# Reordering the work inside the attention slots of a one-core decoder layer

**Profile.** How to read it: one execution, slowest core, us unless ns; L and a number is a source line. 1 busy time by engine, 2 the same in 40 slices (tenths; PEclk the granted TensorE clock), 3 DMA queues, 4 the chain that set the end, 5 groups by cost and what they waited for, 6 DMA issues and landing times.

```text
span 3194.8 us, 54045 instructions
## 1 busy us (share of the span) xinstructions
PE 3009.3 (94%) x21026; PEld 2777.8 (87%) x21026; DVE 2007.6 (63%) x2971; ACT 1361.9 (43%) x1825; POOL 252.0 (8%) x294
## 2 busy tenths in 40 slices
PE   5999998998868999999899999999999999999999
PEld 4899998866767998999899999999999887787777
DVE  4445886654323334643579986777774777787776
ACT  3343332344233333333334445777773443444444
POOL 1000001001000000100011101111100011011110
PEclk8999999989889999999999999999999999999999
DMA  4467778335654996867587878888887889999895
GB/s 163 164 224 279 275 266 207 116 114 182 232 208 159 392 369 255 310 241 260 193 296 272 280 280 289 309 331 307 328 315 265 310 331 334 335 339 331 329 329 186
DMA packets 227188, 854.95 MB, mean 268 GB/s; under 512 B 24768, under 2 KB 47312, under 8 KB 205104
## 3 DMA queue, kind: packets, MB, share of 16 engines
q1 hardware_dynamic: 182336, 563.68, 50.5%
q0 software_dynamic: 27088, 246.09, 21.6%
q10 hardware_dynamic: 17568, 42.48, 3.5%
HBM read 800.44 MB, written 139.26 MB: 294 GB/s over the span
## 4 chain that ended last, share of the span: by engine, by line
PE 75%; DMA 11%; DVE 8%; ACT 3%; issue 2%; DVEq 1%; SPq 0%; ACTq 0%; POOL 0%
PE ps L1546 19%; PE ps L1547 19%; PE ps L1548 19%; DMA raw<-in_v_rows 8%; PE ps L2028 3%; PE ps L2030 3%; PE ps L2029 3%; DVE w_lo L929 3%; PE ps L1993 2%; ACT w_hi L627 2%; DMA kv<-in_k_units 2%; DMA raw<-in_w_proj 1%; PE ps L1646 1%; PE ps L1718 1%; PE ps L1581 1%
## 5 line engine op out<-in xcount | busy, mean ns | idle before, releaser
L929 DVE TENSOR_TENSOR w_lo<-raw,w_hi 128x1024 fp32r<-128x1024 f32 x864 | 1057.4, 1225 | 950.7 <-ACT w_hi L627 944.3
L627 ACT ACTIVATE w_hi<-raw 128x1024 fp32r<-128x1024 f32 x864 | 912.2, 1058 | 1455.4 <-PE ps L1548 1077.8
L1546 PE MATMUL ps<-xs_hi,w_hi 128*128 128x320 f32 (+1 forms) x4672 | 1409.9, 302 | 46.2 <-ACT hb L669 12.4
L1547 PE MATMUL ps<-xs_lo,w_hi 128*128 128x320 f32 (+1 forms) x4672 | 1393.8, 298 | 0.0
L1548 PE MATMUL ps<-xs_hi,w_lo 128*128 128x320 f32 (+1 forms) x4672 | 1393.0, 298 | 0.0
L1546 PEld LDWEIGHTS ps<-xs_hi,w_hi 128*128 128x128 f32 x4672 | 893.0, 191 | 65.6 <-issue 44.2
L1547 PEld LDWEIGHTS ps<-xs_lo,w_hi 128*128 128x128 f32 x4672 | 893.3, 191 | 1.1
L1548 PEld LDWEIGHTS ps<-xs_hi,w_lo 128*128 128x128 f32 x4672 | 892.5, 191 | 0.0
L2028 PE MATMUL ps<-w_hi,cf_hi 128*128 128x512 f32 x1024 | 402.9, 393 | 15.8 <-DVE cf_lo L1499 15.8
L2030 PE MATMUL ps<-w_hi,cf_lo 128*128 128x512 f32 x1024 | 403.5, 394 | 0.0
L2029 PE MATMUL ps<-w_lo,cf_hi 128*128 128x512 f32 x1024 | 403.0, 394 | 0.0
(11 more groups left out here) (295 smaller groups left out, 1888.1 us busy)
## 6 DMA issues: line engine op xcount, KB each, us to landing
raw<-in_w_u SPq DMA_DIRECT2D x256, 512.0 KB, 4.6
raw<-in_v_rows SPq DMA_DIRECT2D x256, 512.0 KB, 6.9
raw<-in_w_gate_oproj SPq DMA_DIRECT2D x136, 512.0 KB, 5.9
raw<-in_w_proj SPq DMA_DIRECT2D x120, 512.0 KB, 4.9
o_sw_k<-in_sw_k POOLq DMA_DIRECT2D x32, 1020.0 KB, 7.5
o_sw_v<-in_sw_v POOLq DMA_DIRECT2D x32, 1020.0 KB, 7.3
kv<-in_k_units SPq DMA_DIRECT2D x104, 256.0 KB, 7.1
kv<-in_v_units SPq DMA_DIRECT2D x104, 256.0 KB, 7.1
```

What stands on the lines that cost most here:

```text
L627: A(w_hi[:, s, :], raw[:, s, :], ACT.Copy).then_inc(hi_done, 1)
L929: TT(w_lo[:, s, :], raw[:, s, :], w_hi[:, s, :].bitcast(F32), ALU.subtract).then_inc(lo_done, 1)
L1546: pe.matmul(out, a_hi, b_hi, start=start, stop=False)
L1547: pe.matmul(out, a_hi, b_lo, start=False, stop=False)
```

**Starting point.**

- time, median of 3: 3199.36 us (3197.07 to 3203.57)
- profiled execution: 3196.39 us, span 3194.8 us
- TensorE matmul busy: 3009.3 us (94%)
- VectorE busy: 2007.6 us (63%)
- ScalarE busy: 1361.9 us (43%)
- mean granted clock of TensorE: 0.971
- chain that ended last: PE 75%, DMA 11%, DVE 8%, ACT 3%

**Task.**

```python
hcat = rmsnorm(x, norm1_g) @ w_in              # conv | window q,k,v | memory q | 3 gates of 2048
conv_out = conv_branch(...)                    # 1024 -> 2048
sw_out  = sw_prompt or sw_sample(...) @ w_sw_o # 3 groups x 4 heads; the sample group reads its state
mem_out = memory_attend(qm, mem_k, mem_v) @ w_mem_o   # 4 heads, 256 memory tokens
gates = sigmoid(h_gate)
merged = gates[0]*conv_out + gates[1]*sw_out + gates[2]*mem_out
h = x + merged @ w_out
y = h + peer_ffn(rmsnorm(h, norm2_g))          # 128 x 128 experts
```

**Change tried.** In each slot TensorE now takes the scores first, then the first half of the gate, the mixing of the head whose probabilities were transposed in the slot before, the sample transposes, half of the state tiles, the second half of the gate, the rest of the state tiles, and at the end the transposes of this slot's own head. Before, the order was gate, transposes, state tiles, mixing, scores. VectorE takes the softmax ahead of its two splits. ScalarE takes copies and the window's exponentials ahead of its first split, the memory's ahead of its second. The sample group's softmax moves from slots 4 and 11 to slots 5 and 12.

```diff
--- before.py
+++ after.py
@@ -95,7 +95,7 @@
 SLOT_N = 3 * KT - NORM_G
 KV_SLOTS = 8
 NEW = G * 4 * NS
-W_SLOT, M_SLOT, S_SCORED, S_TURN = 0, 9, (4, 11), (6, 13)
+W_SLOT, M_SLOT, S_SCORED, S_TURN = 0, 9, (5, 12), (6, 13)
 KM_SLOT, N_TURN, N_BACK, S_BACK = 16, (20, 24), (28, 32), (23, 34)
 
 
@@ -668,10 +668,11 @@
                     split_hi(n + (2 * j + 5))
                     act.copy(tile_view(hb, i * 2 + j), ps[:, j, 0:NT]).then_inc(bank_free, 1)
 
-            def gate(t, per=0, i=None):
+            def gate(t, per=0, i=None, ahead=True):
 
                 n = Place(GATE0 + 2 * t, *([(2 * per, i)] if per else []))
-                split_hi(n + 4)
+                if ahead:
+                    split_hi(n + 4)
                 split_hi(n + 5)
                 if t >= 2:
 
@@ -785,15 +786,16 @@
                 e.then_inc(n_exped, 1)
 
             for s in range(SLOT_N):
-                gate(NORM_G + s)
                 if s < 2 * HG and s % 2:
                     window_copy(s // 2)
                 if M_SLOT < s <= M_SLOT + MH:
                     memory_copy(s - M_SLOT - 1)
                 if s < 2 * HG and s % 2 == 0:
                     window_exp(s // 2)
+                split_hi(Place(GATE0 + 2 * (NORM_G + s) + 4))
                 if M_SLOT <= s < M_SLOT + MH:
                     memory_exp(s - M_SLOT)
+                gate(NORM_G + s, ahead=False)
                 if s in S_SCORED:
                     sample_exp(S_SCORED.index(s))
                 if s in (KM_SLOT + 3, KM_SLOT + 7):
@@ -1248,29 +1250,31 @@
             set_new()
             set_z(0)
             for s in range(SLOT_N):
-                gate(NORM_G + s)
-                if s in S_TURN:
-                    sample_copy(S_TURN.index(s))
-                if s in S_BACK:
-                    sample_keep(S_BACK.index(s))
-                if s in N_TURN:
-                    sample_memory_copy(N_TURN.index(s))
-                if s in N_BACK:
-                    sample_memory_keep(N_BACK.index(s))
-                if s + 1 < SLOT_N:
-                    for n in BATCHES_AT[s + 1]:
-                        if n:
-                            set_z(n)
+                n = Place(GATE0 + 2 * (NORM_G + s))
+                if s < 2 * HG and s % 2 == 0:
+                    window_softmax(s // 2)
+                if M_SLOT <= s < M_SLOT + MH:
+                    memory_softmax(s - M_SLOT)
+                split_lo(n + 4)
                 if s < 2 * HG and s % 2:
                     window_keep(s // 2)
                 if M_SLOT < s <= M_SLOT + MH:
                     memory_keep(s - M_SLOT - 1)
-                if s < 2 * HG and s % 2 == 0:
-                    window_softmax(s // 2)
-                if M_SLOT <= s < M_SLOT + MH:
-                    memory_softmax(s - M_SLOT)
+                if s in S_TURN:
+                    sample_copy(S_TURN.index(s))
+                if s in N_TURN:
+                    sample_memory_copy(N_TURN.index(s))
+                split_lo(n + 5)
+                if s in S_BACK:
+                    sample_keep(S_BACK.index(s))
+                if s in N_BACK:
+                    sample_memory_keep(N_BACK.index(s))
                 if s in S_SCORED:
                     sample_max(S_SCORED.index(s))
+                if s + 1 < SLOT_N:
+                    for m in BATCHES_AT[s + 1]:
+                        if m:
+                            set_z(m)
                 if s in (KM_SLOT + 3, KM_SLOT + 7):
                     sample_memory_max((s - KM_SLOT) // 4)
                 if s + 1 in S_BACK:
@@ -1559,10 +1563,11 @@
             def split_done(n):
                 pe.wait_ge(lo_done, n.value(plus=1))
 
-            def project(n, tile, bank, hi, lo, cols=NT, second_half=None):
-
-                pe.wait_ge(bank_free, tile.value(plus=1))
-                for half in range(2):
+            def project(n, tile, bank, hi, lo, cols=NT, second_half=None, halves=(0, 1)):
+
+                if 0 in halves:
+                    pe.wait_ge(bank_free, tile.value(plus=1))
+                for half in halves:
                     split_done(n + half)
                     if half and second_half:
                         pe.wait_ge(*second_half)
@@ -1613,10 +1618,10 @@
                 for j in range(2):
                     project(Place(PROJ0 + 4 * CT + 2 * j, (4, i)), Place(PROJ_T + 2 * CT + j, (2, i)), j, xs_hi, xs_lo)
 
-            def gate(t, per=0, i=None):
+            def gate(t, per=0, i=None, halves=(0, 1)):
 
                 project(Place(GATE0 + 2 * t, *([(2 * per, i)] if per else [])),
-                        Place(GATE_T + t, *([(per, i)] if per else [])), t % 2, xs_hi, xs_lo)
+                        Place(GATE_T + t, *([(per, i)] if per else [])), t % 2, xs_hi, xs_lo, halves=halves)
 
 
             pe.wait_ge(conv_done, CT // 2)
@@ -1854,31 +1859,35 @@
 
             new_scores()
             for s in range(SLOT_N):
-                gate(NORM_G + s)
+                early = (len(UNITS_AT[s]) + 1) // 2
+                if s < 2 * HG and s % 2 == 0:
+                    window_scores(s // 2)
+                if M_SLOT <= s < M_SLOT + MH:
+                    memory_scores(s - M_SLOT)
+                gate(NORM_G + s, halves=(0,))
                 if s < 2 * HG and s % 2:
-                    window_turn(s // 2)
+                    window_mix(s // 2)
                 if M_SLOT < s <= M_SLOT + MH:
-                    memory_turn(s - M_SLOT - 1)
+                    memory_mix(s - M_SLOT - 1)
                 if s in S_TURN:
                     sample_turn(S_TURN.index(s))
                 if s in N_TURN:
                     sample_memory_turn(N_TURN.index(s))
+                for m in UNITS_AT[s][:early]:
+                    unit(m)
+                gate(NORM_G + s, halves=(1,))
                 if s in S_BACK:
                     sample_turn_back(S_BACK.index(s))
                 if s in N_BACK:
                     sample_memory_back(N_BACK.index(s))
-                for m in UNITS_AT[s]:
+                for m in UNITS_AT[s][early:]:
                     unit(m)
                 if KM_SLOT <= s < KM_SLOT + 2 * NB:
                     sample_memory(s - KM_SLOT)
-                if s < 2 * HG and s % 2:
-                    window_mix(s // 2)
-                if M_SLOT < s <= M_SLOT + MH:
-                    memory_mix(s - M_SLOT - 1)
                 if s < 2 * HG and s % 2 == 0:
-                    window_scores(s // 2)
+                    window_turn(s // 2)
                 if M_SLOT <= s < M_SLOT + MH:
-                    memory_scores(s - M_SLOT)
+                    memory_turn(s - M_SLOT)
 
 
             pe.wait_ge(bank_free, taken(GATE_T + 3 * KT - 1))
```

**Outcome.** New time over old: 0.9913, so faster.

The changed kernel took 3171.56 us (median of 4, 3164.16 to 3174.62), the kernel before 3198.22 us (median of 4). The ratio is 0.9913, with a 95% interval of 0.9894 to 0.9931: 0.87% faster, or some 27 us. The profiled execution took 3164.16 us, the fastest of the four, with a span of 3162.6 us against 3194.8, so the two traces differ by 32.2 us, a little more than the medians do.

A forecast was written before the change was run, and what follows sets the result against it. TensorE was taken to set the pace in the 36 attention slots and later stages. Gains of 18 + 3 + 2 less 4 made 19 us at most, taken as 15 for bandwidth: 3184 us, likely between 3168 and 3199.

The forecast's parts named there:

- The state tiles: TensorE's waits for state tiles, 560 to 1120 us: about 18 of 30.3 us back, eight buffers refilling behind a half gate.
- The sample group's softmax: Slots 5 and 12 and the next: 8 to 10 us of wait in each, only about 3 of 21.2 us back.
- the fourth group of transposes: Sample group's fourth transpose, after its softmax: also waits for a VectorE copy standing behind a softmax and a split.
- every head's mixing find its copy made: Attention slots: window and memory mixing find their copies made, because softmax has a whole slot; no separate size given.
- The clock: TensorE's granted clock: fewer gaps should keep it up, an estimated gain of 2 us.
- the sample-memory transposes: The two sample-memory transposes lose half a gate of cover: a charge of 4 us in all.
- The cut: Gain of 19 us at most taken as 15, some of the state tiles' wait staying for bandwidth.
- The reverse case: Tiles stay transfer-bound, none of 30.3 us back, sample chains cost more than old waits: about 3207 us; slower 0.12.

**Why the prediction was right on the time, and short by almost half on the gain.**

**The main cause.** The change gains where TensorE had waited in the attention slots, and it takes two parts that do little alone. With softmax early and mixing late but all state tiles (the sample group's 256 KB transfers, on which TensorE does its small matmuls) in one burst, the kernel took 0.9973 of the time before; with the tiles in two bursts around half a gate and nothing else, 0.9965; with both, 0.9913. In the traces slots 0 to 14, where window and memory heads have their softmax, shrink by 9.7 us, 10.7 us and 37.2 us. TensorE's idle time there was 55.9 us before, 47.5 and 48.0 us with one part, and 27.5 us with both (each the stretch's length less TensorE's busy time). The bursts take the wait for k tiles from 30.3 to 11.1 us, but alone they lay bare the softmax, whose waits at the mixing and the sample's transposes grow from 23.5 us (12.2, 9.0 and 2.3) to 35.2 us (19.3, 13.6 and 2.3). Early softmax and later mixing take those to 14.3 us (7.5, 5.5 and 1.3), but alone leave 31.7 us of waiting for tiles. A run with the sample group's softmax back in its old slots kept the gain (0.9896), so that move is no part of the cause.

**The state tiles: right.** The prediction expected 18 of 30.3 us back because eight buffers would refill behind a half gate; 18.7 came back, and the run with all tiles in one burst shows that the two bursts did it. What stayed lies about where it was expected, 5.2 us in slot 0 and 5.8 in slot 8, where the prompt's memory keys and values begin to load; that these loads cause the second was not tested. The Trainium skill says in "Perfetto Trace Analysis", under Optimization Strategy, that a gap that repeats on the engine that should be saturated can mean too few buffers for the next tile. No run here changed the number of buffers, and the trace shows another way out: with the same eight the wait fell from 30.3 us in 28 pieces to 11.6 us in 6 once no more than six tiles came in a row.

**The sample group's softmax: mis-sized.** The prediction put 8 to 10 us of wait on each of this group's two chains (scores, softmax, transposes, once for each half of the sequences) and gave back only about 3 us of 21.2. They cost 6.8 us (5.5 and 1.3) and 7.5 us, so that 6.9 us came back, or with the old waits for VectorE's copies counted (2.3 us, which the prediction left out) 9.2 of 23.5. Of the reasons it gave for its charge, the fourth group of transposes in slot 6 did wait for VectorE's copy, but for 1.3 us only: much of the softmax that stands ahead of that copy ran while ScalarE was still at the sample's exponentials (VectorE began it at 871.87 us, and the exponentials last from 871.99 to 875.83). The place of the second wait was wrong. The prediction had every head's mixing find its copy made and the wait at the sample's transposes; in slot 13 a memory head's mixing waited the 7.5 us, because ScalarE made its copy only behind the sample's exponentials, from 979.97 us on.

**The clock: mis-sized.** The prediction gave 2 us for fewer gaps. The busy time of slots 0 to 14 fell by 8.9 us for the same matmuls. The kernel before has nine pieces with a granted clock of 0.50 or 0.51 in these slots, and the changed one four, which begin in or just behind its waits in slots 0, 6, 8 and 13. The sum of the nine (length, busy time of PE and the other engines), the first of the four, and the sum of the four:

```profile
sum 58.20, PE 42.04 PEld 31.94 DVE 6.14 ACT 11.69 POOL 0.00; mean PE 4.67 PEld 3.55 DVE 0.68 ACT 1.30 POOL 0.00
...
791.80:802.10 10.30, 7.12 (x56) 4.94 (x57) 1.94 (x3) 0.52 (x1) 0.00 (x0) 0.50 1.04 386
...
sum 37.50, PE 25.43 PEld 20.08 DVE 9.10 ACT 10.39 POOL 0.00; mean PE 6.36 PEld 5.02 DVE 2.27 ACT 2.60 POOL 0.00
```

TensorE is busy at the low level for 16.6 us less. At half the clock that is worth an estimated 8.3 us, nearly all of the 8.9. A gate's half that starts at the low level shows the price. TensorE in slot 0 of the changed kernel:

```profile
801.46 0.47 PE L1551 MATMUL ps<-xs_lo,w_hi 128*128 128x320 f32 x1
801.73 0.47 PE L1552 MATMUL ps<-xs_hi,w_lo 128*128 128x320 f32 x1
...
802.77 0.31 PE L1552 MATMUL ps<-xs_hi,w_lo 128*128 128x320 f32 x1
802.91 0.31 PE L1550 MATMUL ps<-xs_hi,w_hi 128*128 128x320 f32 x1
```

Matmuls start 0.27 us apart at 1.2 GHz, up to 802.1 us, and 0.14 to 0.15 us apart at 2.4 GHz behind it, so the waits at which the clock fell were paid for again in the matmuls that followed. The Trainium skill, in "TensorE: Matmul & The Clock Gate" under Back-to-back issue gap, has, for an isolated matmul, columns over 1.2 GHz as the cold gap and columns over 2.4 GHz plus 2.5 ns as the warm one. For 320 columns that would be 267 and 136 ns, an estimate from that page. The trace agrees for the cold gap; the warm one measures 147 ns here (6.45 us over the 44 gaps of one gate, from 1105.85 to 1112.30 us in the kernel before), with a weight load for each matmul.

**A cost that was missed, and one overcharged.** The 4 us that the prediction charged for the sample-memory transposes turned into 1.0 us of waiting. But slots 15 to 35 grew by 6.7 us, which no term held. The runs place it: with the bursts alone these slots take 201.97 us, with all of the change but one burst 197.41, against 196.73 before. So it comes with the second burst: it is the price of going back and forth between the gate's matmuls and the tiles'. One slot of the kernel before, with the gate's 48 matmuls, then 48 of the tiles:

```profile
1105.30 0.41 PE L1546 MATMUL ps<-xs_hi,w_hi 128*128 128x320 f32 x1
...
1112.54 1.50 PE L1718 MATMUL ps<-kv,z 128*8 128x128 f32 x48
1113.85 0.40 PE L1723 MATMUL ps<-vnew,pTs 96*8 96x128 f32 x8
```

and the like slot of the changed kernel, with 24 and 24 twice over:

```profile
1069.18 0.42 PE L1550 MATMUL ps<-xs_hi,w_hi 128*128 128x320 f32 x1
...
1072.90 0.84 PE L1723 MATMUL ps<-kv,z 128*8 128x128 f32 x24
1073.67 0.42 PE L1550 MATMUL ps<-xs_hi,w_hi 128*128 128x320 f32 x1
...
1077.38 0.84 PE L1723 MATMUL ps<-kv,z 128*8 128x128 f32 x24
1078.04 0.40 PE L1728 MATMUL ps<-vnew,pTs 96*8 96x128 f32 x8
```

From the first to the last row the old slot takes 8.55 us and the new one 8.86: 0.31 us for one more switch there and back, and some 20 slots with tiles make about 6 us of it, an estimate. The extra time lies at the switches; what takes it there, no run here shows.

**The sum.** The prediction's 19 us of gain were cut to 15 for tiles that might stay bound by bandwidth. By the traces the waits gave about 28 us, the clock 9, and slots 15 to 35, mostly the switching, took back 7. The cut was not needed: the DMA share of slots 0 to 14 rose from 0.58 to 0.72 without bringing the tiles' wait back. The predicted 3184 us was 12 us above the median of 3171.56, which lies inside the range of 3168 to 3199, and that owes something to luck: the cost that was missed hid part of the gain that was missed. Without the 6.7 us of slots 15 to 35 the time would have been near 3165 us, an estimate, and below the range. The reverse case, tiles bound by transfers whatever the order, did not happen.

**What to carry to other kernels.**

When an engine that takes its work in order has filler work (here the state tiles) between a producer and its consumer, moving the filler to mend one wait uncovers another: look for what the filler was hiding, and move the consumer a stage later in the same change. A part of a reordering that gains little alone may still be needed; run the parts singly and together before one is dropped. Count the clock with the waits (9 us beside 28 here), and count a charge for each extra switch between kinds of matmul (0.31 us there and back here).

**What the runs showed of the hardware that was not expected.**

Cutting one run of 48 small matmuls into two around half a gate cost 0.31 us of TensorE's time (8.86 against 8.55 us for one slot) where the trace shows no wait and a granted clock of 1.00. The profile's busy time hides it: the stretch of slots 15 to 35 counts 200.88 us busy against 195.23 us for the same work.
